# Output products from rounded parts and remainders, one column half after the other

## What was changed

The merged rows are no longer left in float32 in `sig`. VectorE adds the two branches of a unit into one of four small places (`merged_rows`), ScalarE writes the rounded part, and GpSimd subtracts it to give the remainder, both into `gated`. `w_out` is loaded in two column halves, each in two transfers; ScalarE rounds each half and VectorE takes the remainder. The output product is three fp32r matmuls in place of one in float32. The column half is the outermost loop: all five tiles for the left half, then all five for the right, so that norm, turning and logits follow the right half's tiles. The last tile is no longer computed with its halves side by side. The places of the expert weights in SBUF and the order in which the first pieces are loaded change with it: eight pieces instead of ten are asked for before the last output product has ended.

```diff
@@ -180,7 +180,8 @@
 LOCAL = AT_END - AT_LOCAL
 
 ROUNDED = {"weights": (AT_LOCAL, 2 * 4 * D), "glu_weights": (AT_KT, 2 * 4 * D), "heads": (AT_Z4, 2 * 4 * TOK),
-           "y": (AT_XM, 2 * 4 * TOK), "glu": (AT_LOCAL + 2 * 4 * D, 2 * 4 * TOK)}
+           "y": (AT_XM, 2 * 4 * TOK), "glu": (AT_LOCAL + 2 * 4 * D, 2 * 4 * TOK),
+           "gated": (AT_Z4, 2 * KD * TOK), "out_left": (AT_KT, 2 * KD * 512), "out_right": (AT_LOCAL + 3072, 2 * KD * 512)}
 
 
 def local_tensor(nc, ctx, name, dt=F32):
@@ -1599,11 +1600,11 @@
     region = Region(local, 0, LOCAL)
     small = Region(c.arena, AT_Z4 + 16 * TOK, AT_KT)
     sig = Region(c.arena, AT_Z4, AT_SSM).take([P, 16, TOK])
-    w_out = Region(c.arena, AT_KT, AT_XM).take([P, KD, D])
     late = Region(local, 0, 3072)
     def halves(name):
         at, size = ROUNDED[name]
-        return Region(c.rounded[name], 0, size).take([P, 2, 4, size // 8])
+        slices = KD if name in ("gated", "out_left", "out_right") else 4
+        return Region(c.rounded[name], 0, size).take([P, 2, slices, size // (2 * slices)])
 
     attn_hl = glu_w_hl = ssm_hl = None
     attn_hl = ssm_hl = halves("weights")
@@ -1616,6 +1617,9 @@
     h = late.take([P, 2, D])
     hT = late.take([P, KD, P])
     raw = Region(c.arena, AT_X2_END, AT_LOCAL).take([P, 4, D])
+    merged_rows = Region(local, 15360, LOCAL).take([P, 4, HALF])
+    raw_out = Region(c.arena, AT_X2_END, AT_LOCAL).take([P, KD, 512])
+    gated, out_hl = halves("gated"), [halves("out_left"), halves("out_right")]
     y = region.take([NCH, CH, SW])
     route = Region(local, 13312, LOCAL)
     tmp = region.take([P, 2, 2, 512])
@@ -1639,7 +1643,8 @@
     over_attn = [at_attn.take([P, 4, 512]) for _ in range(2)]
     over_glu = [at_glu.take([P, 4, 512]) for _ in range(6)]
     over_w1 = Region(c.arena, c.w1_at, c.w1_at + 2048).take([P, 4, 512])
-    c.sets = [[over_w1] + over_attn + over_glu[0:3], over_glu[3:5] + over_high[0:2] + over_low, over_out + [over_high[2], over_glu[5]]]
+    c.sets = [[over_w1] + over_attn + over_glu[4:5] + over_out[0:2], over_out[2:4] + over_glu[0:4],
+              over_high[0:2] + over_low + [over_high[2], over_glu[5]]]
 
     ss = route.take([P, TILES])
     lg = route.take([P, TILES, 36])
@@ -1661,7 +1666,9 @@
     be = route.take([1, BLOCKS - N_EXP, 32])
     bf = route.take([1, BLOCKS + 3])
 
-    sig_in, wo_in, x_in, rt_in = sem("sig_in"), sem("wo_in"), sem("m_x_in"), sem("rt_in")
+    sig_in, x_in, rt_in = sem("sig_in"), sem("m_x_in"), sem("rt_in")
+    wo_in = [[sem(f"wo_in{n}{a}") for a in range(2)] for n in range(2)]
+    merged, s_hi, s_lo, o_hi, o_lo = sem("merged"), sem("s_hi"), sem("s_lo"), sem("o_hi"), sem("o_lo")
     wa_in, wg_in, ws_in = ([sem(f"{name}{k}") for k in range(4)] for name in ("wa_in", "wg_in", "ws_in"))
     y_ps, sq_done, u_ready, y_tanh, y_done, yt_ps, yt_out = (
         sem("y_ps"), sem("sq_done"), sem("u_ready"), sem("y_tanh"), sem("y_done"), sem("yt_ps"), sem("yt_out"))
@@ -1715,26 +1722,38 @@
         sp.dma_start(sig[:, 0:8], c.d["sig"][0:8].rearrange("m p t -> p m t")).then_inc(sig_in, 16)
         sp.wait_ge(w_lo, 12)
         sp.wait_ge(glu_ps, 16)
-        sp.dma_start(w_out[:], c.d["w_out"]).then_inc(wo_in, 16)
+        def out_weights(n):
+            for a in range(2):
+                sp.dma_start(raw_out[:, 4 * a:4 * a + 4], c.d["w_out"][:, 4 * a:4 * a + 4, n * 512:(n + 1) * 512]).then_inc(wo_in[n][a], 16)
+
+        out_weights(0)
         sp.dma_start(x[:, 0:4], c.d["x"][0:SEQ].rearrange("(i p) d -> p i d", p=P)).then_inc(x_in, 16)
         sp.dma_start(x[0:64, 4], c.d["x"][SEQ:TOK]).then_inc(x_in, 16)
+        sp.wait_ge(o_lo, KD)
+        out_weights(1)
+        sp.wait_ge(proj_ps, 16)
+        piece(0, 3)
+        sp.wait_ge(o_lo, 2 * KD)
         piece(0, 1)
         piece(0, 2)
-        sp.wait_ge(proj_ps, 16)
-        for s, p in ((0, 3), (0, 4), (0, 5), (1, 0), (1, 1)):
+        sp.wait_ge(out_ps, TILES)
+        for s, p in ((0, 4), (0, 5), (1, 0), (1, 1)):
             piece(s, p)
-        sp.wait_ge(proj_done, 16)
-        piece(1, 2)
-        piece(1, 3)
         for i in range(TILES - 1):
             sp.wait_ge(h_ready, i + 1)
             sp.dma_start(c.d["h"][i * P:i * P + ROWS[i]], h[0:ROWS[i], i % 2]).then_inc(h_stored, 16)
             sp.wait_ge(h_stored, 16 * (i + 1))
         sp.wait_ge(out_ps, 2 * TILES)
-        for s, p in ((1, 4), (1, 5), (2, 0), (2, 1), (2, 2), (2, 3)):
+        for s, p in ((1, 2), (1, 3), (1, 4), (1, 5), (2, 0), (2, 1), (2, 2), (2, 3)):
             piece(s, p)
         sp.wait_ge(m_ready, 1)
         piece(2, 4)
+
+    def half(u):
+        return slice(u % 2 * HALF, (u % 2 + 1) * HALF)
+
+    def summed(u):
+        return merged_rows[:, u % 4]
 
     def yt_turned(n):
         return c.ps[:, YT_BANK[n % 4], 0:4 * NCH].rearrange("p (t k) -> p t k", t=4)
@@ -1746,6 +1765,10 @@
         pool.wait_ge(y_ps, NY)
         for q in range(2):
             pool.memset(c.X_rows[:, q], 0.0).then_inc(rows_zero, 1)
+        for u in range(16):
+            pool.wait_ge(s_hi, u + 1)
+            pool.tensor_tensor(gated[:, 1, u // 2, half(u)], summed(u), gated[:, 0, u // 2, half(u)].bitcast(F32),
+                               ALU.subtract).then_inc(s_lo, 1)
         last = TILES - 1
         pool.wait_ge(h_ready, TILES)
         pool.dma_start(c.d["h"][last * P:last * P + ROWS[last]], h[0:ROWS[last], last % 2]).then_inc(last_h_stored, 16)
@@ -1819,8 +1842,7 @@
             if u >= 2:
                 pe.wait_ge(proj_done, u - 1)
             product(c.ps[:, 4 + u % 2, 0:HALF], ssm_hl, m, glu_hl, t, 8 if u == 0 else None).then_inc(proj_ps, 1)
-        pe.wait_ge(proj_done, 16)
-        pe.wait_ge(wo_in, 16)
+        pe.wait_ge(s_lo, 16)
         def turn(t):
             r = ROWS[t]
             pe.wait_ge(h_ready, t + 1)
@@ -1841,26 +1863,22 @@
             mm.then_inc(lg_ps, 1)
 
         LAST = TILES - 1
-        for i in range(LAST):
-            for n in range(2):
-                if i >= 1:
-                    pe.wait_ge(x_done, 2 * i + n - 1)
-                for k in range(KD):
-                    mm = pe.matmul(c.ps[:, n, :], sig[:, k, i * P:(i + 1) * P], w_out[:, k, n * 512:(n + 1) * 512],
-                                   start=k == 0, stop=k == KD - 1)
-                mm.then_inc(out_ps, 1)
-            if i >= 1:
+        for v in range(2 * TILES):
+            n, i = v // TILES, v % TILES
+            if v >= 2:
+                pe.wait_ge(x_done, v - 1)
+            for k in range(KD):
+                if i == 0:
+                    pe.wait_ge(o_lo, KD * n + k + 1)
+                if v == TILES + LAST and k == KD // 2:
+                    turn(LAST - 1)
+                for a, (s, m) in enumerate(PAIRS):
+                    mm = pe.matmul(c.ps[0:ROWS[i], v % 2, :], gated[:, s, k, i * P:i * P + ROWS[i]], out_hl[n][:, m, k],
+                                   start=k == 0 and a == 0, stop=k == KD - 1 and a == 2)
+            mm.then_inc(out_ps, 1)
+            if n and 1 <= i < LAST:
                 turn(i - 1)
                 logits(i - 1)
-        pe.wait_ge(x_done, 2 * LAST)
-        for k in range(KD):
-            if k == KD // 2:
-                turn(LAST - 1)
-            for n in range(2):
-                mm = pe.matmul(c.ps[64 * n:64 * (n + 1), n, :], sig[:, k, LAST * P:TOK], w_out[:, k, n * 512:(n + 1) * 512],
-                               start=k == 0, stop=k == KD - 1)
-                if k == KD - 1:
-                    mm.then_inc(out_ps, 1)
         logits(LAST - 1)
         turn(LAST)
         logits(LAST)
@@ -1930,8 +1948,21 @@
             if u < 4:
                 split_hi(2, u)
         glu_rounded(7)
+
+        def out_rounded(n, k):
+            if k % 4 == 0:
+                act.wait_ge(wo_in[n][k // 4], 16)
+            act.activation(out_hl[n][:, 0, k], raw_out[:, k], ACT.Copy).then_inc(o_hi, 1)
+
+        for u in range(16):
+            act.wait_ge(merged, u + 1)
+            act.activation(gated[:, 0, u // 2, half(u)], summed(u), ACT.Copy).then_inc(s_hi, 1)
+            if u >= 8:
+                out_rounded(0, u - 8)
+        for k in range(KD):
+            out_rounded(1, k)
         for i in range(TILES):
-            act.wait_ge(x_done, 2 * i + 2)
+            act.wait_ge(x_done, TILES + i + 1)
             if i:
                 act.wait_ge(h_ready, i)
             if i >= 2:
@@ -2019,25 +2050,36 @@
             if u < 4:
                 split_lo(2, u)
         glu_remainder(7)
+        def out_remainder(n, k):
+            dve.wait_ge(o_hi, KD * n + k + 1)
+            dve.tensor_tensor(out_hl[n][:, 1, k], raw_out[:, k], out_hl[n][:, 0, k].bitcast(F32), ALU.subtract).then_inc(o_lo, 1)
+
         dve.wait_ge(sig_in, 16)
         for u in range(16):
             m, t = u // 2, slice(u % 2 * HALF, (u % 2 + 1) * HALF)
             dve.wait_ge(proj_ps, u + 1)
-            link(dve.tensor_tensor(sig[:, m, t], sig[:, m, t], c.ps[:, 4 + u % 2, 0:HALF], ALU.mult))
```

(25 more changed lines are left out.)

## The program it belongs to

```python
def merge_and_ffn(x, ssm_out, attn_heads, g_mrg, p):
    bsz, t, _ = x.shape
    attn_out = attn_heads @ p['w_attn_proj']
    g_s, g_a = jnp.split(jax.nn.sigmoid(g_mrg), 2, axis=-1)
    x = x + (g_s * ssm_out + g_a * attn_out) @ p['w_out']
    h = rms_norm(x, p['g_ffn']).reshape(bsz * t, D_MODEL)
    return x + hier_moe(h, p).reshape(bsz, t, D_MODEL)
```

## Where the time went without the edit

| what | value |
|---|---|
| median of 3 runs | 1228.23 us (1220.91 to 1230.57) |
| the profiled execution, its span | 1221.74 us, 1219.9 us |
| TensorE, VectorE, ScalarE, GpSimd busy | 1018.7, 435.3, 344.7, 260.0 us |
| first output product starts, last addition of it ends | 593.30 us, 669.05 us |
| gather of the first expert's rows in the chain | 687.20 us, 3.41 us long |
| first expert's gate and up product starts | 692.78 us |
| weight transfers in the chain that ended last | 26.3% of the span |

### Its profile

How to read it: one execution, slowest core, us unless ns; L and a number is a source line. 1 busy time by engine, 2 the same in 40 slices (tenths; PEclk the granted TensorE clock), 3 DMA queues, 4 the chain that set the end, 5 groups by cost and what they waited for, 6 DMA issues and landing times.

```text
span 1219.9 us, 17823 instructions
## 1 busy us (share of the span) xinstructions
PE 1018.7 (84%) x6899; PEld 662.5 (54%) x6899; DVE 435.3 (36%) x957; ACT 344.7 (28%) x687; POOL 260.0 (21%) x567
## 2 busy tenths in 40 slices
PE   5999999878987887989999599987788878788770
PEld 5999999746656654889644333333333333233220
DVE  4445626845773654574313620100000000000006
ACT  6323222434761333251011022322122122212222
POOL 0004980178863310000000011110111110111110
PEclk9999999969997987989999699999999898999995
DMA  9422235242007743345711699999999999999966
GB/s 351 145 70 70 79 128 183 65 178 71 2 7 243 253 128 123 152 147 207 301 52 57 262 403 401 398 405 402 405 396 405 412 398 403 398 402 408 413 272 233
DMA packets 74754, 299.69 MB, mean 246 GB/s; under 512 B 12614, under 2 KB 32966, under 8 KB 48550
## 3 DMA queue, kind: packets, MB, share of 16 engines
q1 hardware_dynamic: 64846, 277.81, 59.0%
q0 software_dynamic: 8672, 19.69, 5.0%
q10 hardware_dynamic: 1152, 1.05, 0.3%
HBM read 284.27 MB, written 25.05 MB: 254 GB/s over the span
## 4 chain that ended last, share of the span: by engine, by line
DMA 27%; PE 23%; DVE 4%; issue 3%; SPq 2%; ACT 1%; POOL 0%; POOLq 0%
DMA local_tail<-in_w_exp 15%; DMA arena<-in_w_exp 12%; PE ps L1768 6%; PE ps L2323 6%; PE ps L1849 5%; PE ps L2340 3%; SPq L2237 1%; PE ps L2310 1%; DVE arena L2482 1%; SPq L2232 1%; PE ps L1792 1%; PE ps L1839 1%; PE ps L1787 1%; PE ps L1860 1%; DMA arena<-scratch_rows 0%
## 5 line engine op out<-in xcount | busy, mean ns | idle before, releaser
L2323 PE MATMUL ps<-arena,local_tail 128*64 128x512 f32 x760 | 197.7, 610 | 28.5 <-DMA arena<-in_w_exp 21.5
L356 PE MATMUL ps<-local_project 128*128 128x288 f32 (+4 forms) x1608 | 207.3, 292 | 15.8 <-DVE local_project L494 11.8
L356 PEld LDWEIGHTS ps<-local_project 128*128 128x128 f32 (+1 forms) x1608 | 206.1, 185 | 16.6 <-DVE local_project L395 11.8
L2425 DVE SCALAR_TENSOR_TENSOR local_tail<-arena,ps 64x512 f32<-64x512 f32 x32 | 21.7, 679 | 421.3 <-ACT arena L2391 421.3
L2323 PEld LDWEIGHTS ps<-arena,local_tail 128*64 128x64 f32 x760 | 63.3, 139 | 135.0 <-issue 133.2
L2340 PE MATMUL ps<-arena 128*64 128x512 f32 x256 | 87.6, 666 | 29.4 <-DMA local_tail<-in_w_exp 13.4
L2268 POOL DMA_INDIRECT scratch_rows<-local_tail,arena x32 | 29.5, 923 | 386.5 <-ACT local_tail L2399 385.4
L2340 PE MATMUL ps<-local_tail,arena 128*64 128x512 f32 x256 | 89.5, 681 | 12.5 <-DMA local_tail<-in_w_exp 12.5
L2323 PE MATMUL ps<-local_tail 128*64 128x512 f32 x264 | 80.1, 596 | 6.6 <-DMA local_tail<-in_w_exp 5.5
L2399 ACT ACTIVATE local_tail<-ps 64x512 f32<-64x512 f32 x64 | 37.9, 592 | 140.2 <-PE ps L2340 139.4
L2340 PEld LDWEIGHTS ps<-arena 128*64 128x64 f32 x256 | 25.9, 151 | 72.9 <-issue 69.5
(11 more groups left out here) (417 smaller groups left out, 1557.8 us busy)
## 6 DMA issues: line engine op xcount, KB each, us to landing
arena<-in_w_exp SPq DMA_DIRECT2D x127, 1024.0 KB, 28.9
local_tail<-in_w_exp SPq DMA_DIRECT2D x65, 1024.0 KB, 28.9
arena<-in_w_rest SPq DMA_DIRECT2D x9, 1024.0 KB, 5.6
arena<-in_w_wide SPq DMA_DIRECT2D x6, 1040.0 KB, 5.2
local_attention<-in_cache SPq DMA_DIRECT2D x40, 128.0 KB, 3.1
arena<-scratch_sig SPq DMA_DIRECT2D x2, 2304.0 KB
arena<-in_x SPq DMA_DIRECT2D x2, 2048.0 KB, 16.4
arena<-in_cache SPq DMA_DIRECT2D x32, 128.0 KB, 3.0
```

Of the source, the lines that this page charges most:

```text
L356: mm = pe.matmul(out, stationary(s, k), moving(m, k), start=k == 0 and a == 0, stop=k == KD - 1 and a == 2)
L2323: mm = pe.matmul(c.ps[SLOTS * u:SLOTS * (u + 1), BANKS[q][u], :], XT[:, 4 * half + k], c.sets[s][2 * half + u][:, k], start=half == 0 and ...
```

## On the chip

Change in run time: +1.2%.

The changed kernel took 1239.45 us (median, 1235.83 to 1241.02) where the kernel before took 1224.57 us in the same comparison. The ratio is 1.0119, with a 95% interval from 1.0086 to 1.0152: about 15 us slower, outside the range of 1214 to 1232 us and on the other side of the forecast of -5 us. The profiled execution took 1235.83 us, with a span of 1233.9 us.

What follows compares the result with a forecast made beforehand. TensorE was to set the pace until the first expert, then 6 MB of weights per expert at 403 GB/s. The terms -9 - 0.7 + 2 + 1 + 2, about -5 us, gave 1223 us, range 1214 to 1232 us.

Steps and rivals of the forecast that it cites:

- it allowed 1 us: Merge loop: VectorE's two 0.46 us operations and one of 0.7 us just fit TensorE's 1.7 us, perhaps 1 us more.
- 3 us had been allowed: Ahead of the first output product: 2 us for the last merged row's rounding and subtraction, 1 us for the merge loop.
- the 1.5 to 2 us forecast: Ahead of the first output product: ScalarE's rounding and GpSimd's subtraction of the last merged row add about 1.5 to 2 us.
- The rival that was named: Merge loop: GpSimd's subtraction takes about 2.5 us, sixteen cost 13 us, time about 1235 us; no chance of its own given.
- The gather's delay: Before the first expert: its rows' gather runs into eight queued weight pieces instead of six; 2 us allowed.
- The output product was to save 9 us: Output product: 240 instructions at 226 ns, 54 us in all, against 63 us before; about 9 us saved.
- a saving of 4 to 5 us: Output product: the saving if it ran at the earlier rate with its clock, mean 0.94, instead of full clock.
- 13 ns at any width: Output product: time per instruction beyond its columns, from 133 ns at 288 columns (120 + 13), giving 226 ns at 512.
- The end followed the first expert: From the first expert on: weight sets are full beforehand, so the end should move by as much as its start.
- The closing chain: After the output product, ahead of the gather: it loses one of its two 0.7 us additions.

## Looking back

### Why the prediction was wrong

**The main cause of the 15 us is a chain across engines in the merge loop.** The merge loop forms the merged rows in 16 units of 128 channels by 288 tokens. The prediction added up VectorE's three operations per unit and found that they just fit into TensorE's 1.7 us, so it allowed 1 us. That was the step that failed, more than the durations. In the second half of the loop VectorE may not begin the next unit before it has the remainder of a `w_out` slice, this waits for ScalarE's rounding of that slice, and ScalarE does that behind the rounding of the same unit's merged row. So one unit is 0.44 + 0.46 + 0.45 + 0.53 + 0.8 us and the hand-overs, 2.77 us, while each engine is idle for part of it. Eight such units and the tail put the first output product 10.2 us later; 3 us had been allowed. The tail, the last merged row's rounding and subtraction, was 1.4 us of it (601.86 to 603.25 us), a little under the 1.5 to 2 us forecast, so the loop itself cost about 8.8 us and not 1. With nothing changed but that ScalarE rounds the slice ahead of its wait for the same unit's merged row, a unit took 1.68 us, the first output product came 7.6 us sooner, and the kernel took 1226.57 us, which is a ratio of 1.0017 (0.9993 to 1.0041) to the kernel before instead of 1.0119.

**The rival that was named did not occur.** GpSimd's subtraction was feared at 2.5 us per unit, a figure without a row behind it. It took 0.81 us. That this rival came to about 1235 us, near the measured 1239, is luck: the delay came by another way. It did slow VectorE: a subtraction of 512 columns took 0.88 us beside it and 0.69 us when GpSimd only wrote zeros and had finished before. With GpSimd's reading gone altogether the first output product was still 7.8 us later than before instead of 10.2. The overlap looks like a wait and not like sharing: GpSimd ended at 594.92 us and VectorE's subtraction 0.55 us later, about 512 columns' worth (the 0.69 us less the 0.16 us that the 288-column and 512-column durations, 0.46 and 0.69 us, leave as fixed part). The first half of the loop says the same for the addition of 288 columns. The longer GpSimd still had to go when it began, the longer it took, 0.72, 0.90 and 1.06 us (starts at 575.04, 578.22 and 581.40 us), and each time it ended 0.31 to 0.32 us after GpSimd did. The Trainium skill says in "SBUF — State Buffer", section "Who interferes with whom", that "A DVE instruction with two SBUF inputs contends with a GpSimd instruction that reads SBUF"; it calls the shared port pair an exclusive lock, and says that the order of issue decides who blocks. This trace agrees: GpSimd began first each time, VectorE ended 0.55 or 0.31 us after it, and GpSimd kept its 0.81 us.

**The gather's delay was foreseen and mis-sized.** The prediction allowed 2 us for the gather of the first expert's rows running into the eight weight pieces queued at the end of the output product. The gather took 8.54 us instead of 3.41, so 5.1 us. With three pieces held back until the gather was done it took 3.28 us, and the first expert started 5.5 us earlier. The length of the queue of pieces is therefore the cause. The Trainium skill states in "DMA: Bandwidth & Descriptors", section "Queues, rings and completion order", that each transfer engine takes turns between its queues. This trace agrees for the end of the gather only: from 699 to 702.5 us the gather's queue moved 0.26 MB while the pieces' queue moved 0.69 MB. Before that the gather waited: its first packet moved 4.3 us after its start, within 1.8 us in the kernel before, while the pieces' queue kept the engines busy all the time. Why no packet of it came through earlier is open.

**The output product was to save 9 us, and saved 1.7.** The output product is the multiplication of the merged rows by `w_out`, 240 instructions after the change. This step missed by 7.3 us, as much as the merge loop with its tail (10.2 us instead of 3) and more than the gather (5.1 instead of 2). Two things were off. At full clock an instruction of 512 columns took 21.27 us / 91 = 0.234 to 5.68 us / 24 = 0.237 us, not 0.226, so 240 of them are about 56.6 us against the 62.6 us before: a saving of 6 us was there. The prediction had taken what an instruction needs beyond its columns as 13 ns at any width. The 0.133 us at 288 columns was right, but at 512 the same working leaves 21 to 24 ns. The last tile of 64 rows gave some of the saving back: without its halves side by side it is 48 instructions, about 11.3 us, where it was 32 in 7.2 us. The rest went to the clock. The prediction had named a saving of 4 to 5 us for the case that the clock stayed at the earlier mean of 0.94 (its 54 us divided by 0.94 leave 5), but put nothing for it into its sum. The float32 product had kept the granted clock at 1.00 from 593 to 668 us. The rounded product had it near the lower level, 1.2 GHz, three times for about 4 us: at its start, and after two of the pauses in which TensorE only turns a tile and computes its logits. A tile's 24 instructions took 7.21 us where the clock fell and 5.68 us where it did not, so each fall costs about 1.5 us, about 4.5 us in all. Before the first fall TensorE had waited 5.5 us for the merge loop, and the granted clock fell during that wait (0.77 from 599 to 601 us, 0.50 from 601 to 603 us). But the slow loop is not all of the reason: with the slice rounded earlier the fall was still there, after a wait of 3.5 us, where the kernel before had waited 1.0 us and kept its clock. The Trainium skill says in "TensorE: Matmul & The Clock Gate", section "HAM oscillation — how this bites in real kernels", that waits between bursts of matmuls make the clock fall again. This trace agrees for the first fall. The two later ones came after 3.6 us of pauses and short matmuls that the kernel before also had between its tiles without a fall. There were two of them with only the three pieces held back as well, one with only the slice rounded earlier and one with GpSimd writing zeros, and none with the slice rounded earlier and the three pieces held back together. So why they come is open.

**What held.** The end followed the first expert: from its start to the end of the span it was 527.1 us before and 528.4 us after, and 526.8 to 527.9 us in three of the four kernels with an edit. With the slice rounded earlier and the three pieces held back it was 530.6 us in the execution that was traced, so there the end did not follow in full; why is open. The closing chain lost its 0.7 us as forecast. The sum that the traces give is +10.2 - 1.7 - 0.7 + 5.1 = +13 us at the first expert, where the prediction had -5. With the slice rounded earlier and the three pieces held back, both at once, the kernel took 1222.21 us, a ratio of 0.9973 (0.9952 to 0.9994): without the loop's order and the gather's delay the change is worth about 3 us, with an interval from 0.7 to 5.9 us.

### What to carry to other kernels

Whether an engine keeps up in a loop is not answered by the sum of its own operations. Follow one turn of the loop through every wait, in the order in which each engine's program stands, and ask whether the turn closes through more than one engine; if it does, its length is the sum along that path, and work that depends on nothing in the turn belongs ahead of the wait. And a latency-critical small transfer that starts when a queue of megabytes has just been filled should be timed as a transfer under load.

### What the runs showed of the hardware

- A VectorE addition or subtraction that reads twice from SBUF and begins during a GpSimd subtraction ended 0.31 to 0.32 us after it at 288 columns and 0.55 us after it at 512. So it grew with the overlap, from 0.46 us to as much as 1.06 us at 288 columns, and from 0.69 to 0.88 us at 512. GpSimd's sixteen subtractions took 0.79 to 0.81 us each, whatever the overlap. VectorE's multiplication, which reads once from SBUF and once from PSUM, kept its 0.45 us beside one (592.62 us, with the slice rounded earlier).
- At full clock a rounded product with 512 columns took 0.234 to 0.237 us, and one with 288 columns 0.133 us (93 in 12.33 us in the chain of the kernel before). Three of the former, 0.71 us, against one product in float32 (two instructions, 27.73 us / 64 = 0.433 us each, 0.87 us) saved 18%.
- The same pauses of TensorE between tiles led to a fall of the clock beside rounded products in some executions and places (two, one, two, none and one in the five kernels, one traced execution each), and beside float32 products in none in the one traced.
- The gather of the first expert's rows took 3.3 to 3.4 us on idle transfer engines and 8.3 to 9.0 us with weight pieces in another queue.
